# V cache pages issued by ScalarE on its own DMA queue instead of SP's

### Which function is being tuned?

```python
def moba_sample(q, k_new, v_new, cache_k, cache_v, page_table, slopes):
    ...
    k_past = cache_k[page_table].reshape(DB, past, H, D)
    ...
    k_mean = jnp.mean(kb.astype(jnp.float32), axis=2)
    ...
    idx, valid = moba_select(qh, q_pos, k_mean)
    ...
    v_sel = cache_v[phys, :, hi[..., None], :].reshape(DB, H, Tn, KS, MOBA_BLOCK, D)
    ...
    o = moba_attend(qh, q_pos, k_sel, v_sel, idx, valid, k_own, v_own, ob * MOBA_BLOCK, slopes)

def trunk_layer(x, hist, start_pos, attend, norm1_g, w_in, w_pool, pool_scale, w_out,
                norm2_g, w_gate, w_up, w_down):
    h = rmsnorm(x, norm1_g)
    z = h @ w_in
    q, k, v, u = jnp.split(z, [ATTN_WIDTH, 2 * ATTN_WIDTH, 3 * ATTN_WIDTH], axis=-1)
    ...
    a = attend(q, k, v)
    p, new_hist = pool_mixer(u, hist, start_pos, w_pool, pool_scale)
    x = x + jnp.concatenate([a, p.astype(a.dtype)], axis=-1) @ w_out
    h2 = rmsnorm(x, norm2_g)
    x = x + (jax.nn.silu(h2 @ w_gate) * (h2 @ w_up)) @ w_down
```

### What does the change do?

V units from number 2 on are no longer issued by SP. ScalarE reads the page table itself and issues the four pages of a unit on its own queue, at a fixed place of its program, with the same wait for v_done. V units 0 and 1, all K pages and all weights stay on SP's queue.

```diff
--- before.py
+++ after.py
@@ -440,12 +440,6 @@
                 sp.dma_start(vpage[:, n % 2, g, :], page(cv, n // NQUADS, 4 * (n % NQUADS) + g)
                              ).then_inc(v_in[n % 2], 16)
 
-            def load_v(n):
-
-                sp.wait_ge(v_done, n - 1)
-                for g in range(4):
-                    load_v_page(n, g)
-
             def load_out_pool(ks_):
                 for k in ks_:
                     load(tile_at(T_OP + k))
@@ -473,8 +467,6 @@
                 if n + 2 < NQUADS * NB:
                     load_k(n + 2)
                 i, j = n // NQUADS, n % NQUADS
-                if i and j:
-                    load_v(NQUADS * (i - 1) + j + 1)
                 if n + 2 < len(KVU_AT):
                     for k in KVU_AT[n + 2]:
                         load_kvu(k)
@@ -484,8 +476,6 @@
                     sp.dma_start(wpool[:, :, :, :], A["w_pool"]).then_inc(wpool_in, 16)
                 if n == NQUADS * NB - 1:
                     load_out_pool(range(4, 5))
-                if i and j == NQUADS - 1:
-                    load_v(NQUADS * i + 1)
                 if n == HEAD0 - 4:
 
                     sp.wait_ge(d_ready, 8)
@@ -494,11 +484,7 @@
                 if n == NQUADS * NB - 4:
                     load_out_pool(range(4))
 
-            load_out_pool(range(5, 7))
-            load_v(NQUADS * NB - 2)
-            load_out_pool(range(7, 8))
-            load_v(NQUADS * NB - 1)
-            load_out_pool(range(8, 16))
+            load_out_pool(range(5, 16))
             for k in range(4):
                 load_out_attn(k)
 
@@ -649,9 +635,21 @@
                 act.wait_ge(y_sc, r + 1)
                 copy(hh[:, c, :], nrm[:, r % 2, :]).then_inc(y_hi, 1)
 
+            act.wait_ge(pages_in, 16)
+
+            def load_v(n):
+
+                act.wait_ge(v_done, n - 1)
+                for g in range(4):
+                    idx = act.value_load(pages[0:1, bass.ds(4 * n + g, 1)], min_val=0, max_val=cv.shape[0] - 1)
+                    act.dma_start(vpage[:, n % 2, g, :], cv[bass.ds(idx, 1), :, :].rearrange("a t n -> (a t) n")
+                                  ).then_inc(v_in[n % 2], 16)
+
             hi_kvu(range(KVU_FIRST))
             for i in range(KVU_STEPS):
                 hi_kvu(KVU_AT[NQUADS * i])
+                if i >= 2:
+                    load_v(NQUADS * (i - 1) + 1)
                 if i >= 2:
                     save_comb(i - 2)
                 if i >= 1:
@@ -659,6 +657,8 @@
                     softmax_turned(i - 1)
                 for j in range(1, NQUADS):
                     hi_kvu(KVU_AT[NQUADS * i + j])
+                    if i:
+                        load_v(NQUADS * (i - 1) + j + 1)
                 if i == KVU_STEPS - 1:
                     rows_out(0)
                     rows_out(2)
@@ -697,11 +698,14 @@
                         hi_out(2, 3)
 
             hi_out(4)
+            load_v(NQUADS * NB - 3)
             save_comb(NB - 2)
             softmax_exp(NB - 1)
             softmax_turned(NB - 1)
             rows_out(4)
             hi_out(5)
+            load_v(NQUADS * NB - 2)
+            load_v(NQUADS * NB - 1)
             act.wait_ge(so_sub, 2)
             nc.scalar.activation(so[:, :, :], so[:, :, :], ACT.Exp).then_inc(so_exp, 1)
             nc.scalar.activation(eo[:, :], eo[:, :], ACT.Exp).then_inc(so_exp, 1)
```

### What did one profiled run look like?

The page is one execution under the profiler, slowest core; times in us unless marked ns, Lnnn a source line. Parts: engine busy times, 40 slices in busy tenths (PEclk is TensorE's granted clock), DMA queues, the critical chain, the costliest instruction groups (busy, mean ns, idle before and its releaser), DMA issues.

```text
span 1421.0 us, 27163 instructions
## 1 busy us (share of the span) xinstructions
PE 1347.4 (95%) x10651; PEld 1254.1 (88%) x10651; DVE 713.9 (50%) x1102; ACT 495.8 (35%) x653; POOL 108.9 (8%) x172
## 2 busy tenths in 40 slices
PE   6999889888888999999999999999999999999998
PEld 6967766566546899999999999999999999999998
DVE  6634332332434347746465555555564646455556
ACT  6322211221333225633333334343433333333334
POOL 4057300000000003100000000000000000000003
PEclk9999999999889999999999999999999999999999
DMA  9889999999999655544444444444454444444442
GB/s 349 291 314 345 413 412 412 413 413 410 344 410 330 232 207 186 194 164 164 165 170 166 162 163 166 170 166 162 164 168 169 164 162 164 168 170 162 163 162 97
DMA packets 91319, 334.14 MB, mean 235 GB/s; under 512 B 10417, under 2 KB 10418, under 8 KB 90866
## 3 DMA queue, kind: packets, MB, share of 16 engines
q1 hardware_dynamic: 91250, 333.22, 64.3%
HBM read 327.77 MB, written 5.40 MB: 234 GB/s over the span
## 4 chain that ended last, share of the span: by engine, by line
PE 78%; DMA 11%; SPq 5%; DVE 3%; issue 2%; ACT 1%; ACTq 0%; DVEq 0%
PE banks L1355 24%; PE banks L1354 24%; PE banks L1356 23%; DMA vpage<-in_cache_v 5%; DMA kpage<-in_cache_k 3%; SPq L426 3%; DMA w_raw<-in_weights 3%; PE banks L1415 2%; PE banks L1431 2%; SPq L440 1%; SPq L430 1%; PE banks L1362 1%; DVE w_lo L799 1%; PE banks L1493 0%; ACT w_hi L551 0%
## 5 line engine op out<-in xcount | busy, mean ns | idle before, releaser
L799 DVE TENSOR_TENSOR w_lo<-w_raw,w_hi 128x1024 fp32r<-128x1024 f32 x360 | 441.9, 1233 | 495.8 <-ACT w_hi L551 495.0
L1354 PE MATMUL banks<-hh,w_hi 128*128 128x288 f32 x2176 | 647.3, 297 | 25.3 <-DVE w_lo L799 23.2
L1355 PE MATMUL banks<-hl,w_hi 128*128 128x288 f32 x2176 | 646.4, 297 | 0.0
L1356 PE MATMUL banks<-hh,w_lo 128*128 128x288 f32 x2176 | 643.5, 296 | 0.0
L551 ACT ACTIVATE w_hi<-w_raw 128x1024 fp32r<-128x1024 f32 x360 | 379.1, 1058 | 732.4 <-PE banks L1356 465.0
L1354 PEld LDWEIGHTS banks<-hh,w_hi 128*128 128x128 f32 x2176 | 412.2, 189 | 39.8 <-issue 19.6
L1355 PEld LDWEIGHTS banks<-hl,w_hi 128*128 128x128 f32 x2176 | 412.4, 190 | 0.1
L1356 PEld LDWEIGHTS banks<-hh,w_lo 128*128 128x128 f32 x2176 | 411.3, 189 | 0.0
L1356 PE MATMUL banks<-ah,w_lo 128*128 128x288 f32 x704 | 207.8, 295 | 0.0
L1355 PE MATMUL banks<-al,w_hi 128*128 128x288 f32 x704 | 207.4, 295 | 0.0
L1354 PE MATMUL banks<-ah,w_hi 128*128 128x288 f32 x704 | 206.6, 293 | 0.5 <-DVE al L1187 0.5
(11 more groups left out here) (171 smaller groups left out, 539.9 us busy)
## 6 DMA issues: line engine op xcount, KB each, us to landing
w_raw<-in_weights SPq DMA_DIRECT2D x360, 512.0 KB, 3.2
kpage<-in_cache_k SPq DMA_DIRECT2D x128, 512.0 KB, 8.8
vpage<-in_cache_v SPq DMA_DIRECT2D x128, 512.0 KB, 8.2
out_y_prompt<-yt SPq DMA_DIRECT2D x4, 512.0 KB, 3.5
xT<-in_x SPq DMA_DIRECT2D x3, 576.0 KB, 8.9
out_k_new<-z SPq DMA_DIRECT2D x1, 1152.0 KB, 6.5
out_v_new<-z SPq DMA_DIRECT2D x1, 1152.0 KB, 8.9
wpool<-in_w_pool SPq DMA_DIRECT2D x1, 1024.0 KB, 9.1
```

The source lines that it names most:

```text
L799: V.tensor_tensor(w_lo[:, s, :], w_raw[:, s, :], w_hi[:, u, :].bitcast(F32), ALU.subtract).then_inc(lo_ready, 1)
L1354: PE.matmul(o, wh, xh[:, c, :], start=start and i == 0, stop=False)
L1355: PE.matmul(o, wh, xl[:, c, :], start=False, stop=False)
L1356: last = PE.matmul(o, wl, xh[:, c, :], start=False, stop=stop and i == len(chunks) - 1)
```

### What were the times without the change?

| | before |
|---|---|
| time, median of 3 runs | 1417.63 us |
| profiled execution: its own time | 1422.75 us |
| profiled execution: span | 1421.0 us |
| TensorE (PE) busy | 1347.4 us, 95% |
| VectorE (DVE) busy | 713.9 us, 50% |
| ScalarE (ACT) busy | 495.8 us, 35% |
| queue q1: bytes, share of 16 engines | 333.22 MB, 64.3% |
| chain that ended last: DMA vpage, DMA kpage, DMA w_raw | 5%, 3%, 3% |

### What happened to the run time?

Slower: a run takes 1.6% more time than it did.

| | before | after |
|---|---|---|
| time, median (4 runs each) | 1417.64 us | 1441.13 us |
| ratio | | 1.0159, 95% interval 1.0135 to 1.0183 |
| profiled execution: span | 1421.0 us | 1438.3 us |
| TensorE (PE) busy | 1347.4 us | 1355.4 us |
| ScalarE (ACT) busy | 495.8 us | 495.7 us |

The kernel became slower by 1.6%; the medians lie 23.5 us apart. The two profiled executions lie 17.3 us apart, since the one of before took 1422.75 us, 5 us over its median; what follows accounts for the 17.3 us. ScalarE's busy time did not move: reading the table and issuing transfers is not counted as busy, and that is where the loss has to be looked for. TensorE's busy time grew by 8.0 us for the same 10651 matmuls, at a granted clock of 0.977 of full speed in place of 0.986.

A forecast was written before the change was run, and what follows sets the result against it. Transfers bound 150 to 350 us, a TensorE-ScalarE-VectorE chain about 360 to 450 us. Losses of 7 + 7 + 5 + 4 = 23 us, against 3 us for V-page waits, made 20 us slower: 1437 us, range 1423 to 1449.

The forecast's parts named there:

- the stretch bound by transfers: From 150 to 350 us, bound by transfers at 413 GB/s: two queues only reorder the same bytes, so no time expected.
- The chain of the steps: About 360 to 450 us, TensorE, ScalarE and VectorE in turn: ScalarE's copy of a head's output comes some 3.6 us later.
- a step with mixers: Decode steps with pooling mixers: about half the later copy is hidden, leaving 1.7 us in each of four, 7 us.
- the other four steps: Decode steps outside the four with pooling mixers: 3.6 us on each of two late ones, 2.4 us on each of two openings.
- the two late steps without mixers: Late decode steps without pooling mixers: the later output copy costs 3.6 us in each, 7 us together.
- the two that open a sequence: Decode steps that open a sequence: 2.4 us lost in each, 5 us together.
- The place ahead of the first head: ScalarE's copies ahead of the first head, which follow a V load as well: 4 us lost.
- The gain on V pages: TensorE's matmul waits for V pages, 365 to 500 us, 3.7 us: set against the loss, say 3 us.

### Why was the prediction right?

Foreseen was a loss of 20 us, 1437 us; measured were 1441.13 us, 23.5 us more than before. The direction and the main cause, ScalarE's time in its program order, were right. In the sum the terms of four steps were far too large and one place was missed; that these nearly cancel is luck.

- **The cause.** ScalarE copies, scales and exponentiates between TensorE and VectorE in each decode step, and now reads four table entries and issues four pages in the middle of that, 1.05 us a page. With SP loading all V pages as before, and ScalarE doing the same reads at the same places but issuing only transfers of 16 bytes into a spare tile, the kernel lost 39.8 us, though there a page took ScalarE 1.35 us; with all pages of the change issued by ScalarE and only the table reads left out, 7.5 us remained of 23.5 us. So the main cause is ScalarE's time in program order, and without the reads most of the loss is gone. For the second queue as such, over which the same 62.92 MB went there, no more than those 7.5 us are left.

- **No time from the stretch bound by transfers.** The prediction put nothing on 150 to 350 us. Right to within 0.3%: with ScalarE issuing only the units of that stretch the kernel took 1.0014 (1.0000 to 1.0029) of the time before. The rate from 200 to 250 us was 413 GB/s with one queue and with two. The Trainium skill, in "DMA: Bandwidth & Descriptors", section "Issuing engines are not separate DMA queues", says that transfers run on the same 16 engines whichever engine started them; these rates agree. That section of the Trainium skill adds that issuing from several engines saves only issue time, and that this is usually small beside the transfer. Here the whole of it is not small: with the table read a page takes 1.05 us of ScalarE, 0.35 us of them the issue, against 1.27 us for 512 KB at 413 GB/s.

- **The chain of the steps.** The prediction said that the copy of a head's output would come 3.6 us later, and a step with mixers 1.7 us later. The copy came 3.4 us after the values' end, and the four steps with mixers grew by 2.2, 1.6, 0.3 and 2.4 us, 6.5 us in all against 7 us. That is what TensorE waited longer for ScalarE's scaling between the mixers: 8.9 us in all, where it was 2.4 us before. The step that grew by 0.3 us multiplies the values of one unit more ahead of its mixers, which hides the rest.

- **Mis-sized: the other four steps.** 3.6 us each were put on the two late steps without mixers and 2.4 us each on the two that open a sequence, 12 us, the latter without a row that gives them. The openings grew by 0.0 and 0.3 us: in that of sequence 7 the reads and issues ran from 423.09 to 426.63 us, while TensorE and VectorE worked through a chain of their own, and the copy came 0.9 us after the head's values in place of 3.4 us. The two late steps grew by 0.4 and 1.0 us. There TensorE had a weight tile of the output projection to multiply while the copy was late. In the last of them the late copy did cost 2.31 us, through ScalarE's exponential and then VectorE, but 1.79 us of waiting for V pages, which the step had before, were gone. With ScalarE issuing only the units of the first copies and the eight steps, 13.3 us were lost, against 23 us of terms less 3 us that were to be hidden.

- **The place ahead of the first head**, where the copies of the prompt's V rows follow a V load as well, was given 4 us, also without a row, and grew by 5.2 us: TensorE waited 3.90 us for a copy in place of 0.25 us, and its next 32 value matmuls took 3.58 us in place of 1.96 us.

- **Missed: the last three units.** The prediction gave them nothing. The eight issues in one go put the exponential of the own-token logits from 1.1 to 10.8 us behind the start of the values, and VectorE and TensorE behind it. With only these units issued by ScalarE the kernel lost 6.2 us (0.44%, 0.30 to 0.59%). This made up for more than half of what the four steps were overrated by.

- **The gain on V pages** was right in kind: TensorE's 3.7 us of waits for V pages are gone after. They had been part of the chain that ended last (V pages made 10.4% of it from 340 to 540 us before); the kernel is slower all the same, since the waits behind ScalarE that came in the same stretch are longer.

### What carries over to other kernels?

An engine that is busy a third of the time can still be a link of the chain: what counts for moving work to it is whether it has an idle gap at that place of its program, at least as long as the new work, and reads and issues count in full though no row calls them busy. Before moving transfers to another queue, look whether the engines that carry them are at their limit; here they were, the rate stayed at 413 GB/s, and only the issuer's time changed hands. If it has to be, take the reads of the indices out of the place where others wait: here most of the loss went with them.

### What did the runs show of the hardware that was not expected?

- A table read is not always the same: 280 ns in the median with page transfers behind each read, 478 ns with 16-byte transfers behind it (455 ns at least), and the issue took 451 ns in place of 349 ns. SP's reads of the same table in that run kept their 269 ns. Why was not tried. The Trainium skill, in "DMA: Bandwidth & Descriptors", section "Latency and other measured facts", gives some 600 ns as the least for a register load of this kind; the shortest here were 262 ns on SP and 275 ns on ScalarE, and the measurement decides.
- Without reads between them, ScalarE's issues took 453 ns in the median, against 349 ns with reads between them: part of the time that the reads had taken came back as issue time.
- A pause of TensorE can cost more than itself. After the 6.42 us in which it waited for a weight tile among the values of the last sequence, its matmuls began at 0.45 us each in place of 0.29 us, with a granted clock of 0.50 of full speed (1.2 of 2.4 GHz) from 489.80 to 492.50 us and of 1.00 from 479 to 484 us; the tile took 1.4 us more. After the 3.90 us of waiting ahead of the first head it was 0.52 from 359.70 to 363.20 us, and 1.6 us more. It need not be so: after 2.43 us of waiting the next 16 key matmuls took 3.38 us in place of 1.92 us, but TensorE had waited 1.2 us for VectorE behind them before and now did not; after 1.98 us of waiting they took 1.92 us, as before.
